# A Strassen MLP on one core: eight weight pieces for the down stage, two inner activations loaded ahead of a store, operands made among the first steps, and neighbouring block products alternating by matmul

## The chip, the cores and the metric

The kernel runs as one program on 1 core of one Trainium2 chip. The metric is the device time of an execution in microseconds (us). Engines are named as the profile names them: PE (TensorE's matmuls), PEld (its weight loads), DVE (VectorE), ACT (ScalarE), POOL (GpSimd) and SP (SyncE); each executes its own instructions in the order in which they are written, and waits on semaphores.

## The reference, cut to what matters

One inference step of a decoder layer for 512 prompt tokens and 8 x 4 sample tokens (544 together). The change touches the last part alone, the MLP:

```python
x = x + y                                              # y: the token mixers, mapped by w_out
hid = jax.nn.relu(jnp.einsum('btd,df->btf', rms_norm(x, norm2_g[l]), w_up[l]))
x = x + jnp.einsum('btf,fd->btd', hid * hid, w_down[l])
```

`w_up` is 2048 x 8192 and `w_down` 8192 x 2048, all in 32-bit floats. Ahead of the MLP stand the input projection, four token mixers over a paged cache, and the output projection.

## The kernel before, in words

**Precision.** Each 32-bit operand is split into a high part (a copy on ACT, rounded to the type that PE reads fast) and a low part (the difference, on DVE). A block product takes three matmuls per step of 128 rows: high by high, high by low, low by high.

**Block products.** The tokens are two halves of 272, the weights are cut into 2 x 2 blocks, and each such product of blocks is made with Winograd's form of Strassen's scheme: seven products P1, P2, P6, P5, P7, P4, P3 in place of eight. `UP_UNITS` = 32 units make 256 hidden rows each, `DOWN_UNITS` = 48 units add to 8 pairs of output rows (`ROW_PAIRS`); unit s of the down stage takes the hidden blocks of `window(s)`, which is 5 or 6 deep (`depth`, L75; 5, 6, 5 in turn), a unit of the up stage is 8 deep. So a product is 24 matmuls of 272 columns in up and 15 or 18 in down, all into one PSUM bank (`product`, L2508).

**The order.** `RUN` (L70 to L74) writes out the order of all 560 products: P1 of unit v, then P3 of unit v-1, then P2, P6, P5, P7, P4 of unit v. At v = 32, the first unit of the down stage, P3 of unit 31 comes first. `AT` is the place of a product in that order. PE, ACT and DVE each walk through `RUN` with a loop of their own, so that the order of every engine's work is fixed by hand:

- *The ring.* The weights of product n, high and low, lie in slot n % 4. ACT makes the high part for product n+4 (`op_high_part`, L1440) once product n is done, DVE then makes the low part (`op_low_part`, L1990).
- *The weight pieces.* SP loads the four blocks A11, A12, A21, A22 of each unit into `RAW` = 6 slots (`piece_slot`, L773; the loop at L960 to L972). A block may be loaded when the one six pieces earlier is free (`freed`, L791). DVE forms the sums of blocks of the next unit in `sum_1` (at P6), `sum_2` (P5), `sum_3` (P7) and `sum_4` (P1 of the unit itself). `sum_1` needs A21 and A22.
- *The results.* P1, P6 and P7 go to one bank (`X_BANK`), and each of them is copied into `lines` by ACT before the next overwrites it (`copy_line`, L1480). After P7, DVE's `first_ends` (L2086) adds lines and banks 0 and 1 into `ends_a`; P3 writes on top of bank 1, so PE waits for `first_ends` of its unit (`combined`) before P3. After P3, `second_ends` (L2095) makes `ends_b`.
- *The up stage's hidden parts.* ACT squares the ends (`first_relu`, `first_squares`, `second_squares`: the last two at P3's place, L1494 to L1502), DVE makes the sums that Strassen's scheme needs in the next stage (`mix_hidden` at P2, L2104), ACT their high part (`hidden_high` at P6), DVE their low part (`hidden_low` at P5, L2114), and POOL stores both in HBM (`store_hidden`, L1090).
- *The down stage.* POOL loads the hidden parts of a block into one of `HID_SLOTS` = 7 slots (`load_hidden`, L1098), and `load_rows` (L1108) brings the rows that the results are added to; `join_a` and `join_b` (L2118, L2128) add. In POOL's queue the store of unit 30 stands ahead of the first loads.

```python
        for n, (u, o) in enumerate(RUN):      # DVE
            if o == P7:
                first_ends(u)
            if o == P3:
                second_ends(u)
            if n + RING < len(RUN):
                op_low_part(n + RING)
            if o == P1:
                sum_4(u)
            if o == P2 and 1 <= u <= UP_UNITS:
                mix_hidden(u - 1)
```

**The entry into the up stage.** While the last tiles of the output projection come out, DVE joins, adds and sums squares per tile (loop over 16 tiles `t`), makes the first sums and ring parts at tile 14, then normalises 16 rows (`normed_row`, L2049) and makes the seven operands of the up stage: differences (`mixed`), high parts on ACT and low parts on DVE (`x_low`, L2060), all before the loop over `RUN`.

Many ACT operations carry the line of a helper, L1135.

Of the kernel before, what the change touches and what calls it, by code (L numbers as in the profile page):

```python
# [70 lines left out]
for _v in range(UNITS_MLP):  # L71
    RUN += [(_v, P1), (_v - 1, P3)] if _v not in (0, UP_UNITS) else [(_v - 1, P3)] * (_v > 0) + [(_v, P1)]
    RUN += [(_v, _o) for _o in (P2, P6, P5, P7, P4)]
RUN.append((UNITS_MLP - 1, P3))  # L74
AT = {_x: _n for _n, _x in enumerate(RUN)}  # L75

# [49 lines left out]
def build_step(nc, xT, w_forget, weights, w_early, params, consts, dconsts, pool_w, lru_w, state_pool,  # L126
# [14 lines left out]
    def at(name, shape, dt, offset):  # L141
        return nc.alloc_sbuf_tensor_at(name, shape, dt, offset=offset)
# [150 lines left out]

    DOWN_RAW = {2: 3, 3: 4, 4: 0, 5: 1, 0: 2, 1: 5}
    down_raw = [at(f"down_raw{i}", [P, 768], F32, A_UP_RAW + 3072 * DOWN_RAW[i]) for i in range(RAW)]
    down_sum = [at(f"down_sum{i}", [P, 768], F32, A_UP_RAW + 3072 * (RAW + i)) for i in range(2)]
    A_ROWS = A_UP_RAW + 3072 * (RAW + 2)
    A_PAIR = [A_XOP0 + 2 * HID, A_PROJ + 2 * HID, A_ROWS, A_ROWS + 16 * HALF]
# [185 lines left out]

    raw_in = [After(s, n) for s, n in zip(x_loaded + k_loaded[:2], 4 * [16] + 2 * [1024])]
    hid_loaded = [After(s, n) for s, n in zip(v_loaded + k_loaded[2:] + [lf_gather], (1024, 1024, 960, 960, 1024, 1024, 144))]
# [286 lines left out]
    def piece_slot(v, block_):  # L773
        m = 4 * v + block_
        return m % RAW, 16 * (m // RAW + 1)

# [11 lines left out]
    def part_of(n, i):  # L788
        return ring[n % RING][:, i, 0:P * depth(RUN[n][0])]

# [10 lines left out]
    def _(sp):  # L801
# [150 lines left out]
        for i in range((C_MLP - C_OUT - 2) // 2):  # L952
            if i >= 1:
# [3 lines left out]
        LAST_UP = 4 * UP_UNITS - RAW  # L957
        held = {0: (LAST_UP,), 1: (LAST_UP + 1,), 2: (LAST_UP + 4,), 3: (LAST_UP + 4, LAST_UP + 5),
                4: (LAST_UP, LAST_UP + 5), 5: (LAST_UP + 1, LAST_UP + 2)}
        for v in range(UNITS_MLP):  # L960
            for b in range(4):
                m = 4 * v + b
                i, _ = piece_slot(v, b)
                if m >= RAW:
                    for before in held.get(m - 4 * UP_UNITS, (m - RAW,)):
                        sp.wait_ge(*freed(before))
                if v < UP_UNITS:
                    src = w_up[v, b]
                else:
                    k0, k1 = window(v - UP_UNITS)  # L970
                    src = w_down[(v - UP_UNITS) % ROW_PAIRS, b][:, P * k0:P * k1]
                sp.dma_start(raw(v, b), src).then_inc(raw_in[i].s, 16)  # L972
# [9 lines left out]
    def _(pool):  # L982
# [129 lines left out]

        for u in range(LAST):
            store_hidden(u)
        for i in range(HID_SLOTS):
            load_hidden(i)
            if i in (1, 3):
                load_rows(i // 2)
        pool.wait_ge(*op_low.at(AT[LAST, P3] + 1))
# [11 lines left out]
    def _(act):  # L1131
        own = Own(act, act_own)

        def f(out, in_, func, **kw):
            return nc.scalar.activation(out, in_, func, **kw)  # L1135
# [337 lines left out]

        for n, (o, s, count) in enumerate(((P1, x_normed, 8), (P2, x_normed, KT), (P6, x_mixed, 2), (P5, x_mixed, 1),
                                           (P7, x_mixed, 3), (P4, x_mixed, 4), (P3, x_normed, KT))):
            act.wait_ge(*s.at(count))
            f(x_op[o][:, 0], op_source(o), ACT.Copy).then_inc(x_op_high.s, 1)
        op_high_part(RING - 1)

        def copy_line(v, n, line):  # L1480
# [46 lines left out]
    def _(dve):  # L1527
# [496 lines left out]
        for t in range(KT):  # L2024
# [16 lines left out]
            if t == KT - 2:  # L2041
                for m in range(RING - 1):
                    op_low_part(m)
            if t >= 1:
# [29 lines left out]
        x_low(P2, quarter(1, 0))  # L2074
# [84 lines left out]
    def _(pe):  # L2159
# [347 lines left out]

        def product(n):  # L2508
            u, o = RUN[n]
# [11 lines left out]
            if u == 0:  # L2521
                pe.wait_ge(*x_op_low.at(o + 1))
            k0 = window(u - UP_UNITS)[0] if u >= UP_UNITS else 0
            out = bank[:, 4 * (u % 2) + BANK[o], 0:HALF]
            first, last = o in (P1, P2, P5, P4), depth(u) - 1
            for k in range(depth(u)):
                if u < UP_UNITS:
                    high, low = x_op[o][:, 0, k], x_op[o][:, 1, k]
                else:
                    i = k0 + k  # L2530
                    if o == P1:
                        pe.wait_ge(*hid_loaded[i % HID_SLOTS].at(16 * (i // HID_SLOTS + 1)))
                    high, low = hid_in[i % HID_SLOTS][:, 0, o], hid_in[i % HID_SLOTS][:, 1, o]
                cols = slice(P * k, P * k + P)
                mm(out, part_of(n, 0)[:, cols], high, start=(first and k == 0), stop=False, skip_group_check=True)  # L2535
                mm(out, part_of(n, 0)[:, cols], low, start=False, stop=False, skip_group_check=True)  # L2536
                ins = mm(out, part_of(n, 1)[:, cols], high, start=False, stop=(k == last), skip_group_check=True)  # L2537
            ins.then_inc(product_done.s, 1)

        for n in range(len(RUN)):  # L2540
            product(n)

# [154 lines left out]
```

## Time and profile before

| | us |
|---|---|
| median of 3 runs | 2427.84 (2424.1 to 2430.02) |
| the profiled execution | 2424.55 |
| its span | 2422.8 |
| PE busy | 2318.0 (96%) |
| PEld busy | 2142.3 (88%) |
| DVE busy | 1652.3 (68%) |
| ACT busy | 1121.7 (46%) |
| POOL busy | 318.0 (13%) |

Read it so: the first half of the span up to some 975 us is the projections and the token mixers; the first matmul of the up stage starts at 992.08 us and the first of the down stage at 1699.04 us. Within a stage a unit repeats another to a few hundredths of a us, so one unit stands for all. PE counts as busy from the start of a matmul to its modelled end, 0.29 us later, while the next one starts after 0.13 us, so a full PE has matmuls on top of each other, and idle time starts only 0.29 us after the last start.

### The profile page before, as it was taken

The numbers are of one execution on the slowest core, as the hardware profiler recorded it, in microseconds if no ns is written. First come the engines' busy times: TensorE is split into PE (matmuls) and PEld (weight loads), VectorE is DVE, ScalarE is ACT, GpSimd is POOL, SyncE is SP. The second block draws the span as 40 slices with busy tenths as digits, with TensorE's granted clock in tenths as the row PEclk, the third lists the DMA queues.
The fourth block names the chain that finished last, engine by engine and source line by source line (L and its number), as shares of the span: only waits on it lengthen the run. The fifth ranks groups of instructions, "written<-read, shape, count | busy, mean of one in ns | idle before, by whom it ended". The sixth has DMA issues, their size and how long they took to land.

```text
span 2422.8 us, 43858 instructions
## 1 busy us (share of the span) xinstructions
PE 2318.0 (96%) x17246; PEld 2142.3 (88%) x17246; DVE 1652.3 (68%) x2214; ACT 1121.7 (46%) x1735; POOL 318.0 (13%) x559
## 2 busy tenths in 40 slices
PE   8999999999999989599999999999699999999999
PEld 7999999855556579499999999999699999999999
DVE  6354555344444376988888888887477878877787
ACT  6244446533323353355555555555244444444443
POOL 0071000245554500000000000001000000000000
PEclk9999999999999999799999999999799999999999
DMA  5332232699999964155555555555865554555644
GB/s 190 105 95 94 88 106 72 241 363 376 367 364 377 368 264 151 44 169 201 188 192 195 184 183 202 201 192 186 356 215 181 190 194 162 198 185 177 220 157 165
DMA packets 139695, 494.12 MB, mean 204 GB/s; under 512 B 27322, under 2 KB 30011, under 8 KB 127843
## 3 DMA queue, kind: packets, MB, share of 16 engines
q1 hardware_dynamic: 92418, 250.70, 31.0%
q0 software_dynamic: 47072, 240.62, 26.0%
q8 instruction: 138, 2.26, 0.4%
q14 instruction: 67, 0.54, 0.1%
HBM read 412.33 MB, written 78.91 MB: 203 GB/s over the span
## 4 chain that ended last, share of the span: by engine, by line
PE 82%; DMA 7%; DVE 7%; issue 2%; ACT 1%; SPq 0%; DVEq 0%; ACTq 0%
PE bank L2535 16%; PE bank L2537 16%; PE bank L2536 16%; PE bank L561 14%; PE bank L566 7%; DMA down_raw<-w_down 5%; PE bank L2430 4%; PE bank L2405 3%; PE bank L2365 2%; DMA hid_in<-hid_parts 1%; PE bank L2307 1%; DMA w_raw<-weights 1%; PE bank L2207 1%; PE bank L2336 1%; DVE ring L1993 1%
## 5 line engine op out<-in xcount | busy, mean ns | idle before, releaser
L2535 PE MATMUL bank<-hid_in,ring 128*128 128x272 f32 x1792 | 518.8, 290 | 46.1 <-DMA hid_in<-hid_parts 25.5
L2535 PE MATMUL bank<-x_op,ring 128*128 128x272 f32 x1792 | 521.3, 291 | 25.2 <-DVE x_op L2062 17.5
L2537 PE MATMUL bank<-x_op,ring 128*128 128x272 f32 x1792 | 521.1, 291 | 0.0
L2536 PE MATMUL bank<-x_op,ring 128*128 128x272 f32 x1792 | 519.0, 290 | 0.0
L2537 PE MATMUL bank<-hid_in,ring 128*128 128x272 f32 x1792 | 517.2, 289 | 0.0
L2536 PE MATMUL bank<-hid_in,ring 128*128 128x272 f32 x1792 | 517.0, 288 | 0.0
L2535 PEld LDWEIGHTS bank<-hid_in,ring 128*128 128x128 f32 x1792 | 339.6, 190 | 50.4 <-issue 32.5
L561 PE MATMUL bank<-x_act,w_hi 128*128 128x364 f32 (+1 forms) x1728 | 378.2, 329 | 1.9 <-DVE w_lo L552 1.8
L2535 PEld LDWEIGHTS bank<-x_op,ring 128*128 128x128 f32 x1792 | 340.3, 190 | 26.5 <-issue 23.7
L2536 PEld LDWEIGHTS bank<-x_op,ring 128*128 128x128 f32 x1792 | 340.8, 190 | 0.0
L2537 PEld LDWEIGHTS bank<-x_op,ring 128*128 128x128 f32 x1792 | 339.8, 190 | 0.0
L2537 PEld LDWEIGHTS bank<-hid_in,ring 128*128 128x128 f32 x1792 | 339.3, 189 | 0.0
L2536 PEld LDWEIGHTS bank<-hid_in,ring 128*128 128x128 f32 x1792 | 338.6, 189 | 0.0
L561 PEld LDWEIGHTS bank<-x_act,w_hi 128*128 128x128 f32 x1728 | 276.1, 189 | 3.4 <-DVE w_lo L552 2.1
L1135 ACT ACTIVATE lines<-bank 128x272 f32<-128x272 f32 x240 | 95.2, 397 | 350.7 <-PE bank L2537 350.7
L566 PE MATMUL bank<-x_act,w_lo 128*128 128x272 f32 x1152 | 234.8, 290 | 0.0
L1993 DVE TENSOR_TENSOR ring<-down_raw,ring 128x640 fp32r<-128x640 f32 (+1 forms) x192 | 165.0, 866 | 79.7 <-ACT ring L1135 79.7
L566 PEld LDWEIGHTS bank<-x_act,w_lo 128*128 128x128 f32 x1152 | 200.7, 189 | 2.8 <-issue 1.3
L1993 DVE TENSOR_TENSOR ring<-up_raw,ring 128x1024 fp32r<-128x1024 f32 x128 | 156.2, 1222 | 67.2 <-ACT ring L1135 67.2
L1135 ACT ACTIVATE ring<-down_raw 128x640 fp32r<-128x640 f32 (+1 forms) x192 | 148.1, 771 | 108.9 <-PE bank L2537 108.9
L1135 ACT ACTIVATE ring<-down_sum 128x640 fp32r<-128x640 f32 (+1 forms) x144 | 111.1, 772 | 135.2 <-PE bank L2537 83.4
L1135 ACT ACTIVATE ring<-up_raw 128x1024 fp32r<-128x1024 f32 x128 | 135.0, 1056 | 54.6 <-PE bank L2537 51.9
(300 smaller groups left out, 3514.0 us busy)
## 6 DMA issues: line engine op xcount, KB each, us to landing
hid_in<-hid_parts POOLq DMA_DIRECT2D x36, 1904.0 KB, 9.1
up_raw<-w_up SPq DMA_DIRECT2D x128, 512.0 KB, 4.1
w_raw<-weights SPq DMA_DIRECT2D x43, 1024.0 KB, 4.9
down_raw<-w_down SPq DMA_DIRECT2D x128, 320.0 KB, 3.2
v_ring<-sb_v POOLq DMA_DIRECT2D x128, 256.0 KB, 5.1
v_ring<-fox_v POOLq DMA_DIRECT2D x120, 256.0 KB, 4.8
hid_parts<-hid_h POOLq DMA_DIRECT2D x32, 952.0 KB, 4.0
hid_parts<-hid_f POOLq DMA_DIRECT2D x32, 952.0 KB, 6.1
```

The source lines that it names most:

```text
L561: ins = nc.tensor.matmul(bank[:, base + b, 0:n], hi, row[:, t:t + n], start=begin, stop=end)
L566: ins = nc.tensor.matmul(bank[:, base + b, 0:HALF], lo, row[:, t:t + HALF], start=False, stop=False)
L1135: return nc.scalar.activation(out, in_, func, **kw)
L1993: v.tensor_tensor(part_of(n, 1), factor(u, o), part_of(n, 0).bitcast(F32), ALU.subtract).then_inc(op_low.s, 1)
L2207: ins = mm(spare[:, h], w, x[:, h * HALF:h * HALF + HALF], start=True, stop=True)
L2307: mm(s[x], proj[rows, (FQ, SQ)[x], h // 2, P * q:P * q + P], proj[rows, (FK, SK)[x], h // 2, 0:n], start=(x == 1), stop=False)
L2365: ins = mm(bank[ROWS * j:ROWS * j + ROWS, 4], q_pad[x][:, b, a], k_ring[:, j, :, a], start=(x == 1 and a == 0), stop=(a == 3))
L2405: ins = mm(bank[ROWS * j:ROWS * j + ROWS, 6], pt_t[:, c, ROWS * j:ROWS * j + ROWS], v_ring[:, (4 * u + c) % V_SLOTS, j], start=(c == 0), s ...
L2430: ins = mm(bank[:, early_bank(i), 0:HALF], wo[t % 2][:, k], y, start=(k == 0), stop=(k == 2 * GT - 1))
L2535: mm(out, part_of(n, 0)[:, cols], high, start=(first and k == 0), stop=False, skip_group_check=True)
L2536: mm(out, part_of(n, 0)[:, cols], low, start=False, stop=False, skip_group_check=True)
L2537: ins = mm(out, part_of(n, 1)[:, cols], high, start=False, stop=(k == last), skip_group_check=True)
```

## The change

It has four parts, all in the MLP.

1. In the down stage weights have eight slots in place of six (the two new ones lie where the ring of the up stage was, and the ring of the down stage is its own, `down_ring`, with shorter slots). From the third unit of the down stage on, a piece waits for the one eight pieces earlier, and SP issues A11, A21, A12, A22.
2. POOL's queue has `load_hidden(0)` and `load_hidden(1)` ahead of the store of unit 30, and the first two row loads stand behind loads 4 and 5, not behind loads 1 and 3.
3. Of the up stage's operands only those of P1, P2, P6 and P5 are made ahead of the loop over `RUN`; those of P7, P4 and P3 are made within it. Eleven rows in place of eight are normalised before the low part of P1, the difference of P5 comes after the sixteenth row, the first sums are made a tile earlier, and the first ring parts at the start of tile 14.
4. P1 of unit u and P3 of unit u-1, neighbours in `RUN`, are executed as a pair whose matmuls alternate, one of each in turn. All waits of P3 come before its first matmul, so ahead of nearly all of the pair. Where P1 is deeper, its surplus steps come first, where P3 is deeper, last.

```diff
+X_HIGH_AT, X_LOW_AT = {0: P7, 1: P4, 2: P3}, {1: P7, 2: P4, 3: P3}
...
-    DOWN_RAW = {2: 3, 3: 4, 4: 0, 5: 1, 0: 2, 1: 5}
-    down_raw = [at(f"down_raw{i}", [P, 768], F32, A_UP_RAW + 3072 * DOWN_RAW[i]) for i in range(RAW)]
+    DOWN_AT = [A_UP_RAW + 3072 * i for i in range(RAW)] + [A_RING + 3072 * i for i in (6, 7)]
+    down_raw = [at(f"down_raw{i}", [P, 768], F32, DOWN_AT[x]) for i, x in enumerate((5, 0, 3, 4, 6, 7, 1, 2))]
+    down_ring = [at(f"down_ring{i}", [P, 2, 768], F32R, (A_RING + 6144 * i) if i < RING - 1 else A_N2) for i in range(RING)]
...
         m = 4 * v + block_
-        return m % RAW, 16 * (m // RAW + 1)
+        if v < UP_UNITS:
+            return m % RAW, 16 * (m // RAW + 1)
+        i = m % 8
+        before = len(range(i, 4 * UP_UNITS, RAW)) if i < RAW else 0
+        return i, 16 * (before + (v - UP_UNITS) // 2 + 1)
...
         for v in range(UNITS_MLP):
-            for b in range(4):
+            for b in (A11, A12, A21, A22) if v < UP_UNITS else (A21, A22, A11, A12) if v < UP_UNITS + 2 else (A11, A21, A12, A22):
                 m = 4 * v + b
                 i, _ = piece_slot(v, b)
-                if m >= RAW:
-                    for before in held.get(m - 4 * UP_UNITS, (m - RAW,)):
-                        sp.wait_ge(*freed(before))
+                if v >= UP_UNITS + 2:
+                    sp.wait_ge(*freed(m - 8))
+                elif v >= UP_UNITS and i in before:
+                    for x in before[i]:
+                        sp.wait_ge(*freed(x))
+                elif v >= UP_UNITS:
+                    sp.wait_ge(*product_done.at(AT[UP_UNITS - 1, P4] + 1))
+                elif m >= RAW:
+                    sp.wait_ge(*freed(m - RAW))
...
-        for u in range(LAST):
+        for u in range(LAST - 1):
             store_hidden(u)
-        for i in range(HID_SLOTS):
+        load_hidden(0)
+        load_hidden(1)
+        store_hidden(LAST - 1)
+        for i in range(2, 5):
             load_hidden(i)
-            if i in (1, 3):
-                load_rows(i // 2)
+        load_rows(0)
+        load_hidden(5)
+        load_rows(1)
+        load_hidden(6)
...
+        x_high(P1)
+        x_high(P2)
         op_high_part(RING - 1)
+        x_high(P6)
+        x_high(P5)
...
+            if n in X_HIGH_AT:
+                x_high(X_HIGH_AT[n])
...
-            if t == KT - 2:
+            if t == KT - 3:
                 sum_1(0)
                 sum_2(0)
                 sum_3(0)
+            if t == KT - 2:
+                for m in range(RING - 1):
+                    op_low_part(m)
...
-        for t in range(HALF_K):
+        for t in range(HALF_K + 3):
             normed_row(t)
-        dve.wait_ge(*x_normed.at(HALF_K))
-        mixed(P5, quarter(0, 1), quarter(0, 0))
         x_low(P1, quarter(0, 0))
-        for t in range(HALF_K, KT):
+        for t in range(HALF_K + 3, KT):
             normed_row(t)
         dve.wait_ge(*x_normed.at(KT))
+        mixed(P5, quarter(0, 1), quarter(0, 0))
+        x_low(P2, quarter(1, 0))
+        op_low_part(RING - 1)
...
-        for o in (P6, P5, P7):
-            x_low(o, x_dif[o][:])
-        dve.wait_ge(*x_mixed.at(4))
-        x_low(P4, x_dif[P4][:])
-        x_low(P3, quarter(1, 1))
-        op_low_part(RING - 1)
+        x_low(P6, x_dif[P6][:])
+        x_low(P5, x_dif[P5][:])
...
+            if n in X_LOW_AT:
+                x_low(X_LOW_AT[n], x_dif[X_LOW_AT[n]][:] if X_LOW_AT[n] in x_dif else quarter(1, 1))
...
-        def product(n):
+        def admit(n):
             u, o = RUN[n]
             pe.wait_ge(*op_low.at(n + 1))
...
+        def product_pair(n):
+
+            admit(n)
+            d, e = depth(RUN[n][0]), depth(RUN[n + 1][0])
+            for k in range(max(0, d - e)):
+                for i in range(3):
+                    one_pass(n, k, i)
+            admit(n + 1)
+            for k in range(min(d, e)):
+                for i in range(3):
+                    one_pass(n, k + max(0, d - e), i)
+                    one_pass(n + 1, k, i)
+            for k in range(d, e):
+                for i in range(3):
+                    one_pass(n + 1, k, i)
+
+        for n, (u, o) in enumerate(RUN):
+            if o == P1 and 1 <= u != UP_UNITS:
+                product_pair(n)
+            elif not (o == P3 and u + 1 not in (UP_UNITS, UNITS_MLP)):
+                product(n)
```

`one_pass(n, k, i)` is matmul i (0 to 2) of step k of product n, with the wait for the hidden block ahead of P1's steps as before; `admit(n)` holds all other waits that `product` had.

## Rows read from the trace of the kernel before

**Rows 1.** The page, part 1: busy time of each engine.
```profile
PE 2318.0 (96%) x17246; PEld 2142.3 (88%) x17246; DVE 1652.3 (68%) x2214; ACT 1121.7 (46%) x1735; POOL 318.0 (13%) x559
```

**Rows 2.** Waits, down stage (1720 to 2422 us): waiter, source, us in total, times, longest.
```profile
PE bank L2535 <- DVE ends_a L2092: 20.6, 15, 2.8
```

**Rows 3.** The chain of waits, 1940 to 1960 us: start, us, what.
```profile
1942.86 9.78 DMA down_raw<-w_down
...
1955.37 0.72 DVE ends_a L2092
```

**Rows 4.** Timeline of PE, 1945 to 1957 us: start, us, what, idle before.
```profile
1956.23 0.36 PE L2535 MATMUL bank<-hid_in,ring 128*128 128x272 f32 x1 [2.54 <-DVE ends_a L2092]
```

**Rows 5.** Timelines of DVE and ACT, entry into the up stage.
```profile
1025.79 1.23 DVE L2004 TENSOR_TENSOR up_sum<-up_raw,up_raw 128x1024 f32<-128x1024 f32 x1 [1.35 <-DMA up_raw<-w_up]
...
1029.33 0.71 DVE L2092 TENSOR_TENSOR ends_a<-lines,bank 128x544 f32<-128x544 f32 x1
...
1036.71 1.06 ACT L1135 ACTIVATE ring<-up_raw 128x1024 fp32r<-128x1024 f32 x1 [1.67 <-PE bank L2537]
```

**Rows 6.** Waits, entry into the down stage (1640 to 1740 us).
```profile
PE bank L2535 <- DMA hid_in<-hid_parts: 25.5, 5, 8.8
```

**Rows 7.** Timeline of PE: first and fifth step of P1 of unit 32.
```profile
1699.04 0.57 PE L2535 MATMUL bank<-hid_in,ring 128*128 128x272 f32 x1 [8.84 <-DMA hid_in<-hid_parts]
...
1719.84 0.60 PE L2535 MATMUL bank<-hid_in,ring 128*128 128x272 f32 x1 [4.78 <-DMA hid_in<-hid_parts]
```

**Rows 8.** Timeline of DVE, unit 48 (down): its first_ends.
```profile
1967.82 0.72 DVE L2092 TENSOR_TENSOR ends_a<-lines,bank 128x544 f32<-128x544 f32 x1
```

**Rows 9.** Timeline of PE: first matmul of P1 of unit 49.
```profile
1969.44 0.29 PE L2535 MATMUL bank<-hid_in,ring 128*128 128x272 f32 x1
```

**Rows 10.** Timeline of PE, up stage: P4's last matmul and the next P1's first.
```profile
1326.84 0.29 PE L2537 MATMUL bank<-x_op,ring 128*128 128x272 f32 x1
1326.96 0.29 PE L2535 MATMUL bank<-x_op,ring 128*128 128x272 f32 x1
```

**Rows 11.** Timeline of PE, input projection: two matmuls on two banks.
```profile
299.99 0.41 PE L566 MATMUL bank<-x_act,w_lo 128*128 128x272 f32 x2
```

**Rows 12.** Timeline of DVE, one unit of the up stage.
```profile
1310.39 1.23 DVE L1993 TENSOR_TENSOR ring<-up_sum,ring 128x1024 fp32r<-128x1024 f32 x1 [0.92 <-ACT ring L1135]
...
1312.67 0.72 DVE L2102 TENSOR_TENSOR ends_b<-lines,bank 128x544 f32<-128x544 f32 x1
...
1316.16 1.23 DVE L1993 TENSOR_TENSOR ring<-up_raw,ring 128x1024 fp32r<-128x1024 f32 x1 [1.65 <-ACT ring L1135]
...
1318.48 0.44 DVE L2112 TENSOR_TENSOR hid_f<-hid_f 128x272 f32<-128x272 f32 x1
...
1323.36 2.13 DVE L2116 TENSOR_TENSOR hid_f<-hid_f,hid_h 128x1904 f32<-128x1904 f32 x1
...
1326.54 0.71 DVE L2092 TENSOR_TENSOR ends_a<-lines,bank 128x544 f32<-128x544 f32 x1
```

**Rows 13.** Timeline of ACT, the same unit.
```profile
1312.04 1.06 ACT L1135 ACTIVATE ring<-up_raw 128x1024 fp32r<-128x1024 f32 x1 [1.68 <-PE bank L2537]
...
1313.55 0.64 ACT L1135 ACTIVATE ends_b<-ends_b 128x544 f32<-128x544 f32 x1
...
1314.56 0.41 ACT L1135 ACTIVATE ends_b<-ends_b 128x272 f32<-128x272 f32 x1
1315.07 1.06 ACT L1135 ACTIVATE ring<-up_raw 128x1024 fp32r<-128x1024 f32 x1
...
1319.33 1.79 ACT L1135 ACTIVATE hid_h<-hid_f 128x1904 fp32r<-128x1904 f32 x1
```

**Rows 14.** The page, part 5: DVE's low parts of the down stage.
```profile
L1993 DVE TENSOR_TENSOR ring<-down_raw,ring 128x640 fp32r<-128x640 f32 (+1 forms) x192 | 165.0, 866 | 79.7 <-ACT ring L1135 79.7
```

**Rows 15.** Waits, first unit of the up stage (1000 to 1045 us).
```profile
PE bank L2535 <- DVE ring L1993: 2.6, 1, 2.6
```

**Rows 16.** Stretches: busy us (x instructions) of PE, PEld, DVE, ACT, POOL; clock; DMA.
```profile
1019.60:1023.00 3.40, 3.04 (x13) 3.05 (x14) 3.40 (x4) 0.00 (x0) 0.00 (x0) 0.50 0.03 5
```

More of the change, by code:

```diff
@@ L483, in at @@
             return self.s, self.left + n
-    raw_in = [After(s, n) for s, n in zip(x_loaded + k_loaded[:2], 4 * [16] + 2 * [1024])]
+    raw_in = [After(s, n) for s, n in zip(x_loaded + k_loaded[:2] + w_piece_in[:2], 4 * [16] + 2 * [1024] + 2 * [16])]
     hid_loaded = [After(s, n) for s, n in zip(v_loaded + k_loaded[2:] + [lf_gather], (1024, 1024, 960, 960, 1024, 1024, 144))]
@@ L788, in part_of @@
     def part_of(n, i):
-        return ring[n % RING][:, i, 0:P * depth(RUN[n][0])]
+        u = RUN[n][0]
+        return (ring if u < UP_UNITS else down_ring)[n % RING][:, i, 0:P * depth(u)]
     def freed(m):
@@ L957, in _ @@
         LAST_UP = 4 * UP_UNITS - RAW
-        held = {0: (LAST_UP,), 1: (LAST_UP + 1,), 2: (LAST_UP + 4,), 3: (LAST_UP + 4, LAST_UP + 5),
-                4: (LAST_UP, LAST_UP + 5), 5: (LAST_UP + 1, LAST_UP + 2)}
+        before = {0: (LAST_UP + 1, LAST_UP + 2), 1: (LAST_UP + 4,), 2: (LAST_UP,), 3: (LAST_UP + 1,),
+                  6: (LAST_UP + 4, LAST_UP + 5), 7: (LAST_UP + 5, LAST_UP)}
         for v in range(UNITS_MLP):
-            for b in range(4):
+            for b in (A11, A12, A21, A22) if v < UP_UNITS else (A21, A22, A11, A12) if v < UP_UNITS + 2 else (A11, A21, A12, A22):
                 m = 4 * v + b
                 i, _ = piece_slot(v, b)
-                if m >= RAW:
-                    for before in held.get(m - 4 * UP_UNITS, (m - RAW,)):
-                        sp.wait_ge(*freed(before))
+                if v >= UP_UNITS + 2:
[7 more added lines that the diff above has]
+                    sp.wait_ge(*freed(m - RAW))
                 if v < UP_UNITS:
@@ L1472, in op_source, with x_high @@
             return x_res[:, k0:k0 + HALF_K, HALF * h:HALF * h + HALF]
-        for n, (o, s, count) in enumerate(((P1, x_normed, 8), (P2, x_normed, KT), (P6, x_mixed, 2), (P5, x_mixed, 1),
-                                           (P7, x_mixed, 3), (P4, x_mixed, 4), (P3, x_normed, KT))):
-            act.wait_ge(*s.at(count))
+        X_READY = {P1: x_normed.at(8), P2: x_normed.at(KT), P6: x_mixed.at(2), P5: x_mixed.at(1), P7: x_mixed.at(3),
+                   P4: x_mixed.at(4), P3: x_normed.at(KT)}
+        def x_high(o):
+            act.wait_ge(*X_READY[o])
             f(x_op[o][:, 0], op_source(o), ACT.Copy).then_inc(x_op_high.s, 1)
+        x_high(P1)
+        x_high(P2)
         op_high_part(RING - 1)
+        x_high(P6)
+        x_high(P5)
         def copy_line(v, n, line):
@@ L2040, in _ @@
             add_to_x(t, n)
-            if t == KT - 2:
-                for m in range(RING - 1):
-                    op_low_part(m)
             if t >= 1:
@@ L2062, in x_low @@
             v.tensor_tensor(x_op[o][:, 1], src, x_op[o][:, 0].bitcast(F32), ALU.subtract).then_inc(x_op_low.s, 1)
-        for t in range(HALF_K):
+        for t in range(HALF_K + 3):
             normed_row(t)
-        dve.wait_ge(*x_normed.at(HALF_K))
-        mixed(P5, quarter(0, 1), quarter(0, 0))
         x_low(P1, quarter(0, 0))
-        for t in range(HALF_K, KT):
+        for t in range(HALF_K + 3, KT):
             normed_row(t)
         dve.wait_ge(*x_normed.at(KT))
+        mixed(P5, quarter(0, 1), quarter(0, 0))
+        x_low(P2, quarter(1, 0))
+        op_low_part(RING - 1)
         dve.wait_ge(*x_mixed.at(1))
         mixed(P6, quarter(1, 1), x_dif[P5][:])
-        x_low(P2, quarter(1, 0))
         mixed(P7, quarter(1, 1), quarter(0, 1))
@@ L2522, in product @@
                 pe.wait_ge(*x_op_low.at(o + 1))
[L2523 to L2537, printed above, removed]
@@ L2538, in product, with one_pass @@
-            ins.then_inc(product_done.s, 1)
-        for n in range(len(RUN)):
-            product(n)
+        def one_pass(n, k, i):
+            u, o = RUN[n]
+            if u < UP_UNITS:
+                operand = x_op[o][:, :, k]
+            else:
+                slot = window(u - UP_UNITS)[0] + k
+                if o == P1 and i == 0:
+                    pe.wait_ge(*hid_loaded[slot % HID_SLOTS].at(16 * (slot // HID_SLOTS + 1)))
+                operand = hid_in[slot % HID_SLOTS][:, :, o]
+            ins = mm(bank[:, 4 * (u % 2) + BANK[o], 0:HALF], part_of(n, i // 2)[:, P * k:P * k + P], operand[:, i % 2],
+                     start=(o in (P1, P2, P5, P4) and k == i == 0), stop=(k == depth(u) - 1 and i == 2), skip_group_check=True)
+            if k == depth(u) - 1 and i == 2:
+                ins.then_inc(product_done.s, 1)
@@ new lines, in product @@
+        def product(n):
+            admit(n)
+            for k in range(depth(RUN[n][0])):
+                for i in range(3):
+                    one_pass(n, k, i)
+        def product_pair(n):
+            admit(n)
+            d, e = depth(RUN[n][0]), depth(RUN[n + 1][0])
+            for k in range(max(0, d - e)):
+                for i in range(3):
+                    one_pass(n, k, i)
+            admit(n + 1)
[4 more added lines that the diff above has]
+            for k in range(d, e):
+                for i in range(3):
+                    one_pass(n + 1, k, i)
```

## The prediction

> **What bounds the kernel.** I read the page first, then the waits and the chain of waits of the down stage, and last the timelines of one up unit. TensorE is busy for 2318.0 of 2422.8 us [rows 1]: time can only come from stretches in which it stands still or from the spacing of its matmuls, and any new wait of TensorE is paid in full. In the down stage the reader is to see one recurring standstill, fifteen waits for `ends_a` on DVE, 20.6 us together [rows 2]. The chain says what one is: a `down_raw` transfer took 9.78 us, so `sum_1` came late, `first_ends` behind it in DVE's queue ended at 1956.10 [rows 3], and P3 started 0.13 us later after 2.54 us of idle time [rows 4]. The other standstills are the entries into the up stage [rows 5] and into the down stage [rows 6, 7]. Inside the up stage TensorE waits for nothing.
>
> **The sum is made against the profiled execution**, 2424.55 us with a span of 2422.8; the median of the runs, 2427.84, is 3.3 us above it. A difference within 0.3% (7 us) can't be told from none.
>
> **Eight pieces.** Before, the last piece of unit v+1 may start only when unit v has passed P1, three products ahead of `sum_1`, and a transfer of 9.78 us does not fit [rows 3]. With eight slots a piece waits for the same piece two units back, so it starts about a unit earlier (13 us in down), and the longest transfer fits. All fifteen waits go: 20.6 us of idle time, and 0.16 us more for each, as a matmul's 0.29 us reach that far beyond the 0.13 to the next start. That is -23 us; bounds 0 and -23. In an undisturbed unit `first_ends` starts at 1967.82 and the next P1 at 1969.44, so it is 0.9 us early [rows 8, 9]; I come back to that margin.
>
> **Alternating matmuls, rate.** 31 pairs of 48 matmuls in up and 47 pairs in down make 2994 matmuls. On both sides of the change of bank from P4 to P1 the starts are 0.12 us apart as elsewhere [rows 10]; two 272-column matmuls of the projection on different banks take 0.41 us together, also 0.12 apart [rows 11]. I take 0. Bounds: 6 ns less or more for each, -18 and +18 us.
>
> **Alternating matmuls, order.** This is the large term. P1's result is now finished one matmul before the pair ends, 3 us later in up. And P3 must be admitted when the pair starts, not after P1, though it waits for `first_ends` of its own unit. A chain that begins at P1's end starts 3 us later and is wanted 3 us earlier. I follow it through one up unit, with 0 at the instant when ACT hears of the end of P3 (1312.04); the steps are from [rows 12, 13], where a product is 3.03 long (1312.04 to 1315.07). Before, P1 is heard of at -3.03, `first_ends` runs 14.50 to 15.21, the next P1 starts at 14.92 [rows 10], and P3 is wanted only at 17.95: 2.6 us to spare.
> After, step by step:
> - ACT hears of P1 at -0.13, 2.90 later, and with it P5's low part on DVE goes from -1.65 to 1.25.
> - `second_ends` follows 2.28 behind, as before: 3.53 to 4.24 (before 0.63).
> - ACT in its order: relu of `ends_b` 4.28, second square 1.01 later, P4's high part 0.31 behind that: 5.60. Before, that part waited for P2's end, at 3.03; it is 2.57 late now.
> - DVE: P4's low part 6.69 (1.09 behind), the last step of `mix_hidden` 9.01 to 9.45 (2.32 behind).
> - ACT: `hidden_high` 9.49 to 11.28. Before it ran 7.29 to 9.08. Behind it comes P3's high part and on DVE P3's low part and `hidden_low`, at 13.52 (before 11.32; each is 2.20 later).
> - DVE: `sum_2` and `first_ends`, 3.18 behind: 16.70 to 17.41.
> - TensorE starts 0.13 after that, at 17.54, and could have at 14.92: a wait of 2.62 us.
> What DVE does next (P2's low part, `sum_3`, P6's) is over by 21, before the pair ends at 23.6, so each unit begins in the same state and the wait returns. Units 1 to 30 have this chain: 30 x 2.62 = +79 us. Bounds: 2.0 to 3.1 us each, for hand-overs that I read to 0.1 us at a dozen places: +60 and +93.
> In down there are no hidden parts to make. From P5's low part at 1.1 to `first_ends` there are ten DVE steps, eight on pieces of 0.87 us at most [rows 14] (0.1 of it overlapped) and two of 0.63: `first_ends` ends near 9.4. Four products behind the pair and P4 take 5 x 1.88 = 9.4 us in a five-deep unit and 11.3 in a six-deep one. So it is just in time; I take 0, with a bound of 0.2 us in each of 47 pairs, +9.
>
> **Inner activations ahead of a store.** In POOL's queue seven loads stand behind the store of unit 30. TensorE waits 25.5 us for them in five waits [rows 6]; P1 of unit 32 starts at 1699.04 with the first load and gets the fifth at 1719.84, 5.2 us for each with two row tiles among them [rows 7]. With loads 0 and 1 ahead, two of the five have landed when the stage begins, and both row tiles are behind load 4: the fifth lands two loads and the row tiles earlier, about 11 us. Against that the store comes 2.2 us later (`hidden_low` in the chain above). -9 us, bounds -5 and -13. P3 of unit 31 waits for its `first_ends` in this cover. Behind it `join_a` wants rows 0 to 3 some 10 us after the fifth load; a delay there would take the ring's lead of four products first.
>
> **Operands among the first steps.** DVE is the bound up to `first_ends` at 1029.33, with one gap of 1.35 us for a weight [rows 5]. The change moves row normalisations, P5's difference and three low parts, but all stay on DVE and ahead of the same `first_ends`. P1, P2 and P6 start 1 to 3 us earlier; the first pair starts at 1029.33 - 1.35 - 0.6 (three sums are a tile earlier) + 0.71 + 0.13 = 1028.2 and ACT hears of its end 6.3 later, at 1034.5, against 1036.71 [rows 5]: -2 us, bounds 0 and -4. The three high parts that move on ACT lie in its waits for products; were they late, P7 would wait.
>
> **The clock.** Behind a wait of 2.6 us [rows 15] the granted clock was 1.2 GHz for 3.4 us and 13 matmuls took 3.04 us, 0.23 each [rows 16] in place of 0.126: 1.4 us lost. Behind the idle 2.54 us of [rows 4] the matmuls kept their spacing. The new waits leave 2.46 us idle, nearest to the second; I take three falls, +4 us, bounds 0 and 30 x 1.4 = +42.
>
> **Sum:** -23 + 0 + 79 + 0 - 9 - 2 + 4 = +49 us, on 2424.55: 2474 us.
>
> **Rivals.**
> - *The clock falls in most of the thirty waits.* For it: one of the two waits nearest in length. Against: the shorter of them, and a late pair shifts the next wait. 2470 + 42 = 2512 us. Chance 0.12. The Trainium skill, "TensorE: Matmul & The Clock Gate", section "A second HAM failure mode: psum-queue depth-cycling", tells of a kernel that went through PSUM banks in turn, idled briefly between groups of matmuls and had its clock go back and forth; by that page this rival is the result.
> - *The up stage hides the later P1* (not slower). It is decided in DVE's queue ahead of `first_ends`: if the wait is under 34 / 30 = 1.1 us, the other parts pay for it. That takes 1.5 us out of the chain, as if ACT took P4's high part ahead of the squares; the order in the code speaks against it. At a wait of 0.5 us: 2424.55 - 34 + 15 = 2406 us. Chance 0.08.
> - *Alternation shortens matmuls.* By the columns alone 272 take 113 ns at 2.4 GHz, 12.6 ns less than seen; for 2994 matmuls -38 us: 2436 us. Against it [rows 10, 11]. Chance 0.04. [...]
> - *The pieces don't do what they say:* the waits for weights stay, as the transfers share their engines with `hid_in`. 2474 + 23 = 2497 us. Chance 0.06.
>
> **The numbers.** Forecast 0.70, rivals 0.12, 0.08, 0.04, 0.06. The range is 2440 to 2520: below it takes in waits of 2.0 us without a fall (2451) and most of the third rival, above the clock and the pieces. Faster 0.07 (nearly all of the second rival), same 0.04, slower 0.89.
>
> **What would show it.** In the up stage a unit takes 23.8 us, not 21.2; the waits list TensorE some 30 times waiting for DVE's `ends_a`, 70 to 80 us. In down no wait of `down_sum` for a transfer, and none for `ends_a` beyond 0.2 us. P1 of unit 32 waits three times, not five. The matmuls of a pair stand 0.126 us apart. Units of 21.2 us in up would prove the large term wrong, a granted clock under 0.95 there the clock's.

## The result and the profile after

The changed kernel takes 2475.58 us (median of 4 runs, 2472.89 to 2475.94) against 2427.73 for the kernel before (4 runs): a ratio of 1.0196, 95% interval 1.0178 to 1.0214. It is 48 us slower; forecast were 2474 us, in a range of 2440 to 2520. The profiled execution has a span of 2471.2 us, 48.4 more than before.

Cut by the starts of TensorE's matmuls in the two traces, the 48.4 us lie so:

| stretch | before | after | change | forecast |
|---|---|---|---|---|
| to the first matmul of the up stage | 992.1 | 989.5 | -2.5 | } -2 |
| its first eight products | 44.4 | 44.4 | 0.0 | } |
| rest of the up stage | 653.4 | 735.7 | +82.3 | +79 and +4 for the clock |
| entry: last matmul of up to the end of P1 of unit 32 (the first matmul of P2) | 30.8 | 21.9 | -8.9 | -9 |
| rest of the down stage | 697.1 | 674.6 | -22.5 | -23 |

The page, part 1, against [rows 1]: TensorE's busy time is the same to 0.2%, its share of the span is not.

```profile
PE 2322.1 (94%) x17246; PEld 2143.7 (87%) x17246; DVE 1643.6 (67%) x2214; ACT 1107.5 (45%) x1735; POOL 318.8 (13%) x559
```

The waits of 1040 to 1765 us, the stage in which TensorE had waited for nothing (waiter, source, us in total, times, longest):

```profile
DVE ring L2021 <- ACT ring L1154: 189.5, 91, 5.7
...
PE bank L2559 <- DVE ends_a L2116: 71.0, 30, 2.4
```

There are thirty waits, all for `first_ends` (L2116 now; the helper `f` of ACT is L1154, the ring's low part L2021). DVE, which holds TensorE up, itself stands still for 190 us waiting for ACT: neither DVE nor ACT is full, the three engines wait for each other in a ring. One unit shows how. First DVE, whose rows answer to [rows 12]:

```profile
1321.60 1.23 DVE L2021 TENSOR_TENSOR ring<-up_sum,ring 128x1024 fp32r<-128x1024 f32 x1 [4.27 <-ACT ring L1154]
...
1323.88 0.71 DVE L2126 TENSOR_TENSOR ends_b<-lines,bank 128x544 f32<-128x544 f32 x1
```

Then ACT, against [rows 13]:

```profile
1320.23 0.40 ACT L1154 ACTIVATE lines<-bank 128x272 f32<-128x272 f32 x1 [5.23 <-PE bank L2559]
...
1325.98 1.04 ACT L1154 ACTIVATE ring<-up_raw 128x1024 fp32r<-128x1024 f32 x1
...
1329.85 1.80 ACT L1154 ACTIVATE hid_h<-hid_f 128x1904 fp32r<-128x1904 f32 x1 [1.59 <-DVE hid_f L2136]
```

And the end of the chain one unit earlier, DVE's `hidden_low` and `first_ends`, and what TensorE did then:

```profile
1310.02 2.13 DVE L2140 TENSOR_TENSOR hid_f<-hid_f,hid_h 128x1904 f32<-128x1904 f32 x1
...
1313.21 0.71 DVE L2116 TENSOR_TENSOR ends_a<-lines,bank 128x544 f32<-128x544 f32 x1
```

```profile
1314.07 0.74 PE L2559 MATMUL bank<-x_op,ring 128*128 128x272 f32 x4 [2.39 <-DVE ends_a L2116]
```

ACT hears of P1 at 1320.23, so the zero of the prediction's chain is at 1320.36 here. P5's low part is then at 1.24 (foretold 1.25), `second_ends` at 3.52 (3.53), P4's high part at 5.62 (5.60), `hidden_high` at 9.49 (9.49). One unit earlier ACT hears of P1 at 1296.48 and the zero is 1296.61; the chain's end there is `first_ends` at 16.60 (16.70) and TensorE's start at 17.46 (17.54). From one pair's start to the next a unit takes 23.75 us (23.8 foretold), and TensorE's idle time is 2.39 us (2.46).

The granted clock fell three times in the stage. One of the three stretches (columns as in [rows 16]), with 14 matmuls in 3.5 us:

```profile
1241.10:1244.60 3.50, 3.10 (x14) 3.13 (x15) 3.50 (x4) 1.32 (x2) 0.53 (x1) 0.51 0.95 387
```

The entry into the down stage, against [rows 6, 7]. P1 of unit 32 now has its first two steps at once and waits three times, not five:

```profile
1769.78 0.91 PE L2559 MATMUL bank<-hid_in,down_ring 128*128 128x272 f32 x6
1781.64 1.05 PE L2559 MATMUL bank<-hid_in,down_ring 128*128 128x272 f32 x3 [10.95 <-DMA hid_in<-hid_parts]
1786.18 1.05 PE L2559 MATMUL bank<-hid_in,down_ring 128*128 128x272 f32 x3 [3.48 <-DMA hid_in<-hid_parts]
1790.75 4.52 PE L2559 MATMUL bank<-hid_in,down_ring 128*128 128x272 f32 x22 [3.52 <-DMA hid_in<-hid_parts]
```

Of the fifteen waits of [rows 2] one is left from 1800 us to the end, at the first pair of the stage, ahead of P3 of unit 32, and it is not for weights. The profile names no releaser, but DVE's timeline has one: `first_ends` of unit 32 ends at 1804.79, 0.10 us before TensorE starts, and ahead of it in DVE's queue stands `hidden_low` of unit 31.

```profile
1801.16 2.14 DVE L2140 TENSOR_TENSOR hid_f<-hid_f,hid_h 128x1904 f32<-128x1904 f32 x1
...
1804.08 0.71 DVE L2116 TENSOR_TENSOR ends_a<-lines,bank 128x544 f32<-128x544 f32 x1
```

```profile
1804.89 0.36 PE L2559 MATMUL bank<-hid_in,down_ring 128*128 128x272 f32 x1 [2.26 <-issue]
```

### The profile page after: what moved, and what is told of

It reads as the page before. It is cut to its first block, busy times and chain, and to the rows that moved or that the text cites. A ratio compares the mean times of both kernels' runs of the same rounds, so it can differ in the third digit from the quotient of the medians.

```text
span 2471.2 us, 43857 instructions
## 1 busy us (share of the span) xinstructions
PE 2322.1 (94%) x17246; PEld 2143.7 (87%) x17246; DVE 1643.6 (67%) x2214; ACT 1107.5 (45%) x1735; POOL 318.8 (13%) x559
## 3 DMA queue, kind: packets, MB, share of 16 engines
q8 instruction: 138, 2.26, 0.4%
## 4 chain that ended last, share of the span: by engine, by line
PE 70%; DVE 11%; issue 11%; ACT 6%; DMA 2%; SPq 0%; DVEq 0%; ACTq 0%; POOL 0%
PE bank L2559 35%; PE bank L564 14%; PE bank L569 7%; ACT ring L1154 4%; PE bank L2456 4%; PE bank L2431 3%; PE bank L2391 2%; DVE up_sum L2050 2%; DVE up_sum L2039 1%; ACT ends_b L1154 1%; DMA hid_in<-hid_parts 1%; PE bank L2333 1%; DVE ends_b L2126 1%; DVE ends_a L2116 1%; DMA w_raw<-weights 1%
## 5 line engine op out<-in xcount | busy, mean ns | idle before, releaser
L2559 PE MATMUL bank<-x_op,ring 128*128 128x272 f32 x5376 | 695.8, 292 | 96.3 <-DVE ends_a L2116 76.3
L2559 PEld LDWEIGHTS bank<-x_op,ring 128*128 128x128 f32 x5376 | 689.1, 191 | 103.5 <-issue 103.5
L2559 PE MATMUL bank<-hid_in,down_ring 128*128 128x272 f32 x5376 | 676.5, 288 | 20.2 <-DMA hid_in<-hid_parts 18.0
L2559 PEld LDWEIGHTS bank<-hid_in,down_ring 128*128 128x128 f32 x5376 | 675.3, 189 | 21.3 <-DMA hid_in<-hid_parts 18.8
L1154 ACT ACTIVATE lines<-bank 128x272 f32<-128x272 f32 x240 | 94.3, 393 | 444.3 <-PE bank L2559 444.2
L2021 DVE TENSOR_TENSOR ring<-up_sum,ring 128x1024 fp32r<-128x1024 f32 x96 | 117.3, 1222 | 154.1 <-ACT ring L1154 154.1
L2021 DVE TENSOR_TENSOR down_ring<-down_sum,down_ring 128x640 fp32r<-128x640 f32 (+1 forms) x144 | 124.9, 868 | 120.3 <-ACT down_ring L1154 119.8
L2021 DVE TENSOR_TENSOR ring<-up_raw,ring 128x1024 fp32r<-128x1024 f32 x128 | 156.0, 1219 | 42.1 <-ACT ring L1154 42.1
L2021 DVE TENSOR_TENSOR down_ring<-down_raw,down_ring 128x640 fp32r<-128x640 f32 (+1 forms) x192 | 161.7, 862 | 23.1 <-ACT down_ring L1154 23.1
L1154 ACT ACTIVATE down_ring<-down_raw 128x640 fp32r<-128x640 f32 (+1 forms) x192 | 147.7, 769 | 27.9 <-PE bank L2559 27.1
L1154 ACT ACTIVATE down_ring<-down_sum 128x640 fp32r<-128x640 f32 (+1 forms) x144 | 111.2, 772 | 93.9 <-PE bank L2559 89.6
L1154 ACT ACTIVATE ring<-up_sum 128x1024 fp32r<-128x1024 f32 x96 | 100.8, 1050 | 104.0 <-DVE up_sum L2039 104.0
L2456 PE MATMUL bank<-proj,wo 128*128 128x272 f32 x512 | 137.3, 400 | 3.0 <-DVE xh L1933 1.9
L1154 ACT ACTIVATE ring<-up_raw 128x1024 fp32r<-128x1024 f32 x128 | 134.2, 1049 | 0.0
```

Of the source, the lines that this page charges most:

```text
L2021: v.tensor_tensor(part_of(n, 1), factor(u, o), part_of(n, 0).bitcast(F32), ALU.subtract).then_inc(op_low.s, 1)
L2456: ins = mm(bank[:, early_bank(i), 0:HALF], wo[t % 2][:, k], y, start=(k == 0), stop=(k == 2 * GT - 1))
L2559: ins = mm(bank[:, 4 * (u % 2) + BANK[o], 0:HALF], part_of(n, i // 2)[:, P * k:P * k + P], operand[:, i % 2], start=(o in (P1, P2, P5, P4) ...
```

## The experiments

Twelve kernels, all compared with the kernel before on the same chip. Those without an interval were run once. A table by stretch follows at the end of the section.

### The pairs taken out

```diff
-            if o == P1 and 1 <= u != UP_UNITS:
-                product_pair(n)
-            elif not (o == P3 and u + 1 not in (UP_UNITS, UNITS_MLP)):
-                product(n)
+            product(n)
```

> The changed kernel with its products one after another again, in the order of RUN; the other three parts of the change stay. If the waits for first_ends in the pairs of the up stage are the whole loss, the up stage goes back from 735.7 us to 653.4, TensorE waits for nothing in it, and the store of unit 30 comes 2 us earlier: about 2391 us, 35 us under the kernel before. If alternating matmuls were themselves faster (the rival), the matmuls would stand further apart than in the changed kernel's pairs and the gain would be smaller than 82 us. If the loss came from another part, the time stays near 2475.

Measured: 2383.08 us, ratio 0.9823 (0.9806 to 0.9839) to the kernel before. The up stage is back at 653.4 us and TensorE waits for nothing in it. The waits of the pairs are the loss, and the other three parts are a gain of 1.8%. The time is 8 us under what was expected: 4.4 of it lie in the first eight products (40.0 us, not 44.4), since there too P1 of unit 1 runs under the wait for `first_ends`; 2.1 lie in the down stage.

### Pairs in the down stage alone

```diff
-            if o == P1 and 1 <= u != UP_UNITS:
+            if o == P1 and u > UP_UNITS:
                 product_pair(n)
-            elif not (o == P3 and u + 1 not in (UP_UNITS, UNITS_MLP)):
+            elif not (o == P3 and UP_UNITS <= u < UNITS_MLP - 1):
                 product(n)
```

> Pairs in the down stage alone. By the forecast first_ends is just in time there and the spacing doesn't change: the same time as without pairs, 2391 us, within 3. If alternation saves up to 12 ns for each of 1506 matmuls, up to 18 us less; if first_ends is late by 0.2 us in each pair, 9 us more.

Measured: 2387.98 us, ratio 0.9842 (0.9825 to 0.9858), 5 us over the kernel without pairs. The down stage takes 676.6 us against 672.5. TensorE waits once, 1.99 us at the first pair (1718.20), as in the changed kernel (2.26 us); `first_ends` is in time in all others. Behind this wait the granted clock stood at 1.2 GHz for 3.4 us, which costs about 2 us and is most of what the stage takes beyond the changed kernel's 674.6; there no fall followed.

The rate of alternating matmuls is measured here too. The mean from one start to the next in the pairs is 125.5 ns, for the same products one after another 125.0; in up it is 125.1 in the changed kernel's pairs and 125.9 without. Over 2994 matmuls the two differences together are under 1 us. Alternation changes the rate by nothing that matters here.

### The pairs alone, on the kernel before

The edit is the fourth part of the change and nothing else.

> The kernel before with the pairs and nothing else. The up stage as in the changed kernel, +82 us. In the down stage every third unit still has its late weights, and P1 no longer runs under that wait, since P3's waits stand ahead of it: 14 waits longer by one product of 1.9 us, +26. The entry into the down stage is 2 us longer. About 2534 us. Rival: the waits for weights cost the same whether or not P1 is ahead: about 2509 us.

Measured: 2631.44 us, 97 us over what was expected. The up stage is as expected (739.0 us). The down stage takes 816.2 us, not 697.1, and the miss lies there. Its waits, 1860 us to the end:

```profile
DVE down_sum L2004 <- DMA down_raw<-w_down: 98.4, 28, 5.2
...
PE bank L2533 <- DVE ends_a L2092: 50.1, 15, 4.8
PE bank L2533 <- issue: 43.0, 14, 3.9
```

DVE waits for weights 28 times, in two units of three and not in one, and TensorE 29 times for 3.2 us on average. The chain of waits says why:

```profile
2004.20 0.83 DVE down_sum L2022
...
2005.05 7.49 DMA down_raw<-w_down
...
2015.00 0.72 DVE ends_a L2092
```

With six slots the last piece of a unit starts behind `sum_4` (L2022), and `sum_4` hangs on P1's end, which the pair puts off by 1.9 us. So the load starts later, `sum_1` wants it when it did, and the wait that remains is in front of the whole pair. I had counted the second effect and not the first. The chain is not all of the 119 us, though: the idle time of the stage grew by some 81 us with its hand-overs, and the rest, some 37 us, is the clock. Behind these waits it fell to 1.2 GHz 19 times, for 92 us together; in the kernel before it fell once, for 3.4 us. So the pieces' worth beside the pairs holds a good deal of clock. The eight pieces, worth 23 us alone, are worth some 140 us beside the pairs: the down stage has 674.6 us with both.

### DVE's order: hidden_low behind first_ends

```diff
             if o == P7:
                 first_ends(u)
+                if 1 <= u <= UP_UNITS:
+                    hidden_low(u - 1)
...
-            if o == P5 and 1 <= u <= UP_UNITS:
-                hidden_low(u - 1)
```

> The changed kernel with DVE's hidden_low behind first_ends in place of ahead of sum_2. If the wait is made by DVE's queue as the chain says, first_ends ends 2.05 us earlier and the wait of each pair falls from 2.6 us to about 0.6: 2475 - 61 = 2414 us, with no fall of the clock. If first_ends waits for P7's line on ACT and not for its place in the queue, nothing changes: 2475 us.

Measured: 2416.71 us. TensorE's waits in the up stage:

```profile
PE bank L2559 <- DVE ends_a L2116: 21.2, 30, 2.2
```

Twenty-three have 0.42 to 0.47 us of idle time, 0.6 from start to start over the usual spacing, as worked out; seven have 1.3 to 2.2. The store of the hidden parts is late now and ACT's squares wait for it (48.2 us in 30 waits for the transfer of `hid_f`), which is the likely reason for the seven. The clock did not fall in the stage. The wait at the first pair of the down stage shrinks as well, to 0.13 us, so it too was made by `hidden_low` ahead of `first_ends`. `first_ends` is held by its place in DVE's queue.

### ACT's order: P4's high part ahead of the squares

```diff
-            if n + RING < len(RUN):
+            if n + RING < len(RUN) and not (o == P2 and 1 <= v <= UP_UNITS - 1):
                 op_high_part(n + RING)
...
             if o == P3 and v < UP_UNITS:
                 first_squares(v)
+                if v < UP_UNITS - 1:
+                    op_high_part(n + 1 + RING)
                 second_squares(v)
```

> The changed kernel with P4's high part on ACT ahead of second_squares, the mechanism that the second rival of the prediction named. By the same chain: P4's high part at 3.03, mix_hidden ends at 8.0, hidden_high 8.0 to 9.8, first_ends 15.25 to 15.96: a wait of 1.2 us in place of 2.6, 2475 - 43 = 2432 us. If squares and not the high part hold the chain, 2475.

Measured: 2428.76 us; thirty waits of 0.96 us of idle time, 28.7 us together, 1.1 from start to start over the usual spacing. The same chain with one link moved gives its time to 4 us, on ACT as on DVE. Each of the two kernels ran once, and neither had a fall of the clock in the stage, which accounts for some 4 us of what they gained there.

### The two halves of the mechanism: pairs set half apart

```diff
-            for k in range(max(0, d - e)):
+            lead = 4 if RUN[n][0] < UP_UNITS else max(0, d - e)
+            for k in range(lead):
                 for i in range(3):
                     one_pass(n, k, i)
             admit(n + 1)
-            for k in range(min(d, e)):
+            for k in range(min(d - lead, e)):
                 for i in range(3):
-                    one_pass(n, k + max(0, d - e), i)
+                    one_pass(n, k + lead, i)
                     one_pass(n + 1, k, i)
-            for k in range(d, e):
+            for k in range(d - lead, e):
                 for i in range(3):
                     one_pass(n + 1, k, i)
```

> The changed kernel with pairs of the up stage set half apart: the first four steps of P1 alone, then four steps of each in turn, then the last four of P3. P1 ends 1.5 us before the pair, and P3 is admitted 1.5 us after its start. By the chain both halves of the 2.6 us shrink: second_ends is bound by P3's end, P4's high part goes out at 4.1, first_ends ends at 15.9, and P3 is wanted at 16.3: no wait in the up stage, 653.4 us, the time of the kernel without pairs, about 2386 us. If the alternation as such held TensorE up, or only one half of the mechanism counted, about half of the waits' 82 us would stay: 2430 us.

Measured: 2387.79 us, ratio 0.9846 (0.9824 to 0.9868). TensorE waits for nothing in the up stage (652.8 us), though half of each pair still alternates. So it is not alternation that costs, but where P1 ends and where P3 must be admitted. The edit moves both at once; how much each costs alone was not tried.

### A longer wait: what the clock does

```diff
-            if o == P7:
+            if o == P7 and not 1 <= u < UP_UNITS:
                 first_ends(u)
...
             if n + RING < len(RUN):
                 op_low_part(n + RING)
+            if o == P7 and 1 <= u < UP_UNITS:
+                first_ends(u)
```

> The changed kernel with DVE's first_ends one step later in the up stage, behind P2's low part: 1.14 us more in each of 30 waits, +34 us. It asks what a wait of 3.8 us does to the clock. If the clock falls in most of such waits, 1.5 us more for each: up to 2552 us and a granted clock well under 1 in the up stage. If it falls as seldom as with 2.6 us (3 times), 2510 us.

Measured: 2579.07 us, more than either of the two sums. The waits have 3.5 us of idle time each, and the clock fell at all thirty, for 6.8 us and not for 3.4. The mean clock over the stage (0.88), and the first fall (0.50):

```profile
1050.00:1870.00 820.00, 714.78 (x5047) 709.14 (x5046) 527.68 (x541) 363.39 (x480) 32.78 (x62) 0.88 0.44 152
1053.60:1060.40 6.80, 5.60 (x25) 5.63 (x26) 3.33 (x4) 1.10 (x2) 0.00 (x0) 0.50 0.91 327
```

25 matmuls stand in 6.8 us, where at 0.126 us each and after the 1.2 us of idle time there is room for 44. The stage grew by 105.5 us over the changed kernel's: 34 for the waits and 71 for the clock, 2.4 us for each wait. The first rival of the prediction was a real danger, one us of waiting away.

### Each of the other parts alone, on the kernel before

> The kernel before with the eight pieces alone. Fourteen of the fifteen waits of the down stage for late weights go, as in the changed kernel: 697.1 us become about 675, and the time 2424.5 - 22 = 2402 us. If the transfers are slow by contention and not by their late start, waits remain and the gain is under 10 us.

Measured: 2401.05 us against 2424.34 beside it, and no wait of TensorE from 1740 us on. As expected: the transfers were late by their start.

> The kernel before with loads 0 and 1 ahead of the store and the rows moved back. P1 of unit 32 waits three times; the fifth load lands 11 us earlier than before (without the 2.2 us by which the pairs put off the store): from the last up matmul to the end of P1 some 20 us in place of 30.8, 2413 us. If the loads only share the same bandwidth, the fifth lands when it did and the time is 2424.

Measured: 2420.13 us, 4 us gained and not 11. The entry alone is shorter by more than expected, 17.6 us against 30.8. But the loads run beside the weights of unit 32, whose last pieces, with six slots, are still on their way. The chain of waits:

```profile
1676.23 8.13 DMA down_raw<-w_down
...
1685.95 2.15 DVE hid_f L2121
```

`sum_1` waits for a transfer of 8.13 us, `hidden_low` (L2121) stands behind it, the store is 3 us late, and P3 of unit 31 waits 3.71 us for its `first_ends`. 6.3 us are lost in the up stage and 3.7 in down. In the kernel with eight pieces and no pairs TensorE waits for nothing there.

> The kernel before with the operands among the first steps and the first sums a tile earlier. The up stage begins 2.5 us earlier, P1 at 989.5; what it waits for in the first unit stays about the same, as DVE is the bound: 2 us less, 2422 us. Rival: without the pairs the first P3 is wanted later, so the gain may be 1 to 2 us larger.

Measured: 2420.43 us against 2424.34: -3.9, of which 4.4 lie in the first eight products (40.0 us). That is the rival's case: without pairs the first P3 is wanted later. Neither this gain nor that of the loads is clear of noise by itself, with one run on each side.

### More loads ahead of the store, without pairs

```diff
-        load_hidden(0)
-        load_hidden(1)
-        store_hidden(LAST - 1)
-        for i in range(2, 5):
+        for i in range(5):
             load_hidden(i)
+        store_hidden(LAST - 1)
```

The kernel with three ahead moves `load_hidden(2)` alone.

> Without pairs, and with all five loads that P1 of unit 32 needs ahead of the store of unit 30. They can then start as products P1, P2, P6, P5 and P7 of unit 31 end, 3 us apart, and take 4.6 us each: the fifth lands about 3 us after the stage could begin. That takes some 12 us more out of the entry: 2391 - 12 = 2379 us. Against it: rows 0 to 3 and the store come behind, join_a of unit 32 may wait for rows and give 4 to 8 us back.

> Without pairs, and three loads ahead of the store. Between the two: the fifth load lands some 4.6 us earlier than with two ahead: 2386 us.

Measured: 2382.0 us (ratio 0.9826, 0.981 to 0.9842) and 2381.91 us, no better than 2383.08 with two. With five ahead the entry is 7 us shorter (13.9 us), but TensorE still waits 4.9 and 5.1 us for its last two loads: the 16 transfer engines are full (their busy share is 1.00 from 1664 to 1700 us). And what was put behind comes back: ACT's squares of unit 31 wait 17.9 us for the late store, and behind them TensorE waits 3.9 us for ACT's copy of a line. The down stage is 5.5 us longer than with two ahead. The entry is now bound by the bytes that it moves; their order only says who waits.

| us | up begins | first 8 products | rest of up | entry | rest of down |
|---|---|---|---|---|---|
| before | 992.1 | 44.4 | 653.4 | 30.8 | 697.1 |
| changed | 989.5 | 44.4 | 735.7 | 21.9 | 674.6 |
| no pairs | 988.7 | 40.0 | 653.4 | 21.1 | 672.5 |
| pairs in down | 989.7 | 40.0 | 653.4 | 21.4 | 676.6 |
| pairs only | 992.5 | 45.7 | 739.0 | 31.4 | 816.2 |
| `hidden_low` later | 988.9 | 43.1 | 682.1 | 22.8 | 673.1 |
| ACT's order | 991.2 | 44.6 | 688.1 | 21.4 | 676.7 |
| half apart | 988.0 | 41.5 | 652.8 | 21.7 | 676.1 |
| longer wait | 991.4 | 44.6 | 841.2 | 18.3 | 676.8 |
| pieces only | 990.5 | 44.6 | 653.4 | 33.1 | 672.8 |
| loads only | 990.6 | 44.6 | 659.7 | 17.6 | 700.8 |
| operands only | 991.3 | 40.0 | 653.4 | 30.8 | 698.3 |
| five ahead | 991.3 | 40.0 | 653.4 | 13.9 | 678.0 |
| three ahead | 989.9 | 40.0 | 653.4 | 19.1 | 672.8 |

The first column also says how well one profile tells: it differs by 2.1 us between kernels that are the same up to there (before, pairs only, pieces only, loads only) and by 3.4 between those that have the change's operands (988.0 to 991.4).

## Why the prediction was right, point by point

- **Alternation, order: +79.** Measured +82.3 for the stage with the three falls of the clock, so +78 without them at 1.4 us each. The chain held step by step to 0.1 us, and two of its links were moved: DVE's order took 54 us out of the stage and ACT's 48, the falls' 4 us among them, and a pair set half apart took out all of it. Rival 2, that the up stage hides it, fell.
- **Alternation, rate: 0.** Under 1 us over all pairs. Rival 3 fell.
- **Eight pieces: -23.** Measured -22.5 in the changed kernel and -23.3 alone. Without pairs the stage is 24.6 shorter, and the pairs give 2.1 of it back. Rival 4 fell. What I had not seen is that the pairs would have made this stage far worse without the pieces (+119 us, some 37 of them the clock's), so the parts don't add up: taken alone they change the time by +207 (by its span), -23, -4 and -4 us, together by +48.
- **Pairs in down: 0, bound +9.** Measured +2 to +4: one wait at the first pair, 0.5 ns for each matmul and, in the kernel with +4, one fall of the clock. The forecast said that in down there are no hidden parts to make; in the first unit those of unit 31 still are, and `hidden_low` holds `first_ends` there as it does in up. Everywhere else the forecast's "just in time" was right, and close: in every third unit `first_ends` ends 0.12 to 0.16 us after the pair has begun, and P3 is wanted 0.38 us into it, behind three matmuls of P1 alone. (The margin of 0.9 us that the forecast read before leaves out the hand-over; with it 0.8 is left.)
- **Loads ahead of the store: -9.** Measured -8.9, with the three waits of the forecast. Its two terms, -11 and +2.2, were both too large: without pairs the entry is 9.7 us shorter, and the pairs add 0.8 (and 1.2 of idle time ahead of P3 of unit 31, which counts in the up stage).
- **Operands: -2.** Measured -2.5, all of it ahead of the first matmul, in a column in which kernels that are equal up to there differ by up to 3.4; so this can't be told from nothing. The path was not the forecast's either: the first pair starts at 1026.56, not 1028.2, after 4.03 us of idle time, but the clock stood at 1.2 GHz from 1026.1 to 1029.5, and ACT hears of the pair's end at 1034.04 (1034.5). Without pairs the first eight products take 4.4 us less, so here the first pair uses up what the operands give.
- **The clock: +4, three falls.** There were three. Rival 1 fell. The term was right in size with reasoning that was thin, so this is luck: I had one wait of 2.62 us of idle time that was followed by a fall and one of 2.54 that was not, and had passed over a third in the same trace, 2.84 us at 1736.2, that was. Thirty of 2.39 gave three falls in the changed kernel and five in the kernel with the pairs alone; thirty of 3.5 gave thirty. Three is also the count of one execution, the shortest of four: the others took 2.4 to 3.1 us longer at a mean granted clock of 0.984 to 0.985 in place of 0.987, so they may have had a fall or two more.

The number came within 2 us since the small terms were also right or cancelled, which is luck in part; the large one was not.

## What to carry to other kernels

Before the order of work changes on the engine that bounds a kernel, write down for each result when it is finished and for each operand when it is wanted, in the order of every engine's queue: interleaving two products moves the first one's end and the second one's begin by a whole product each, and the engines behind need that slack even where neither is busy for more than 83% of the time (DVE before: 17.67 of 21.20 us). Ask too what the moved end releases: here it also released a load, so that a part of the change that was worth 23 us alone was worth 140 beside the other, the clock's part included. A version without the pairs keeps the rest and is 1.8% faster than the kernel before.

## What the runs showed of the hardware

Matmuls of 272 columns in 32-bit form start 125 to 126 ns apart, on one PSUM bank or on two in turn. A TensorE that stood still for 2.39 us of every 23.8 had its clock lowered to 1.2 GHz in 3 of 30 cases (5 of 30 in the kernel with the pairs alone); for 3.5 us of every 27.3 in all 30, and for twice as long (6.8 us). Thirty waits of 0.96 us and thirty of 0.4 to 2.2 us lowered it in no case. But length alone does not tell: at the first pair of the down stage, where the clock had been at 1.2 GHz for 17 to 20 us not long before, a single wait of 2.0 to 2.3 us was met by a fall in four kernels of five (pairs in down, ACT's order, half apart, longer wait), and in the changed kernel it was not. Alternation between two banks without idle time (half apart, up stage) lowered nothing. A wait that grows by 1.1 us can so cost 3.5.
